# Stick-breaking attention: another order of ScalarE's two functions, and VectorE's clip and last multiply over both keys at once

**Profile.** One profiled execution on the slowest core, in us unless ns is written; L12 is line 12 of the kernel. 1 busy time (PEld: TensorE's weight loads), 2 busy tenths in 40 slices (PEclk: granted clock), 3 DMA queues, 4 the chain that ended last, 5 costly groups with the idle time before them and its releaser, 6 DMA issues.

```text
span 3063.6 us, 44860 instructions; the slowest of 8 cores (3037.3 to 3063.6 us)
## 1 busy us (share of the span) xinstructions
PE 2446.8 (80%) x13616; PEld 970.6 (32%) x13616; DVE 1877.9 (61%) x3277; ACT 1666.8 (54%) x1885; POOL 339.0 (11%) x428
## 2 busy tenths in 40 slices
PE   4688878867777677767775656899999989899999
PEld 2343333332222222222221111344434434344444
DVE  5877767772999999999999998331313132232311
ACT  5575757652899899989997998211111111111110
POOL 2211111100000000000002000202020212122100
PEclk9899989868899989989997898999999999999999
DMA  7401111001000000000016000748382938373653
GB/s 209 108 29 41 48 35 46 22 12 24 1 1 1 11 1 1 1 11 1 1 26 126 1 1 13 131 85 147 66 162 73 158 84 142 85 129 97 110 104 82
DMA packets 66757, 185.86 MB, mean 61 GB/s; under 512 B 6112, under 2 KB 18400, under 8 KB 66528
## 3 DMA queue, kind: packets, MB, share of 16 engines
q0 software_dynamic: 39200, 110.64, 21.7%
q1 hardware_dynamic: 27328, 72.37, 7.3%
HBM read 268.44 MB, written 20.97 MB: 94 GB/s over the span
## 4 chain that ended last, share of the span: by engine, by line
PE 52%; ACT 21%; issue 12%; DVE 7%; DMA 6%; ACTq 0%; POOLq 0%; DVEq 0%; SPq 0%; POOL 0%
ACT E L688 11%; PE pz L588 10%; PE po L569 4%; DMA ring<-wgu 4%; PE pz L447 4%; PE po L574 4%; PE pc L569 4%; PE pc L574 4%; PE po L303 4%; ACT X L703 3%; PE pz L540 3%; PE pz L338 2%; PE po L477 2%; PE pz L413 1%; PE po L498 1%
## 5 line engine op out<-in xcount | busy, mean ns | idle before, releaser
L688 ACT ACTIVATE E<-pz 128x2048 bf16<-128x2048 f32 (+1 forms) x288 | 513.4, 1783 | 19.0 <-PE po L477 10.6
L891 DVE TENSOR_TENSOR E<-E,X 128x1024 bf16<-128x1024 bf16 (+1 forms) x576 | 380.9, 662 | 0.4 <-ACT X L703 0.4
L694 ACT ACTIVATE L<-L 128x1024 bf16<-128x1024 bf16 (+1 forms) x288 | 291.1, 1011 | 89.6 <-DVE L L922 84.6
L588 PE MATMUL pz<-Wd,actT 128*128 128x512 bf16 x1408 | 306.3, 379 | 1.1 <-DVE actT L994 1.1
L461 PE MATMUL pc<-L,sl 128*128 128x512 bf16 (+1 forms) x512 | 201.1, 393 | 116.4 <-ACT X L703 114.7
L703 ACT ACTIVATE X<-pc 128x1024 bf16<-128x1024 f32 (+1 forms) x288 | 278.5, 967 | 12.3 <-PE pc L463 9.5
L646 ACT ACTIVATE expS<-pz 128x768 bf16<-128x768 f32 (+1 forms) x192 | 178.4, 930 | 180.9 <-PE pz L338 180.4
L899 DVE TENSOR_SCALAR E<-E 128x1024 bf16<-128x1024 bf16 (+1 forms) x576 | 215.3, 416 | 71.7 <-ACT E L688 66.2
L994 DVE TENSOR_TENSOR actT<-po,sg 128x512 bf16<-128x512 f32 x88 | 60.9, 692 | 293.8 <-PE po L574 293.8
L463 PE MATMUL pc<-L,tri 128*128 128x512 bf16 (+1 forms) x576 | 224.1, 400 | 4.1 <-ACT X L703 4.0
L1110 POOL DMA_DIRECT2D ring<-wgu x176 | 95.8, 544 | 1147.3 <-PE pc L574 579.5
(11 more groups left out here) (129 smaller groups left out, 3818.5 us busy)
## 6 DMA issues: line engine op xcount, KB each, us to landing
ring<-wgu POOLq DMA_DIRECT2D x176, 512.0 KB, 5.9
xs<-x SPq DMA_DIRECT2D x32, 512.0 KB, 5.8
cs<-rope SPq DMA_DIRECT2D x32, 512.0 KB, 3.9
xf<-x SPq DMA_DIRECT2D x32, 512.0 KB, 8.5
out<-xf SPq DMA_DIRECT2D x32, 512.0 KB, 2.6
Wp<-w_pairs POOLq DMA_DIRECT2D x8, 768.0 KB, 9.4
Wd<-w_down POOLq DMA_DIRECT2D x2, 2816.0 KB, 41.7
oA_d<-oAt POOLq DMA_DIRECT2D x32, 128.0 KB, 2.2
```

The lines of the kernel that those rows point to most:

```text
L588: ins = e.matmul(banks[ny % 2], lhsT=actT[:, fc, blk(b4)], rhs=Wd[:, fc, ts(half)], start=(fc == 0), stop=(fc == NFC - 1))
L688: e.activation(out=E2[t % 5][:, :, :, q0:512], in_=pz[:, :, :, q0:512], func=AF.Exp).then_inc(a_E, 1)
L694: e.activation(out=L2[t % 3][:, :, q0:512], in_=L2[t % 3][:, :, q0:512], func=AF.Ln, bias=1.0, scale=1.0).then_inc(a_sp, 1)
L891: e.tensor_tensor(out=E, in0=E, in1=X2[t % 2][:, :, q0:512], op=ALU.mult).then_inc(d_A, 1)
```

**Old kernel.**

- median of 3 runs: 3068.79 us (3054.73 to 3221.1)
- profiled execution: 3065.15 us; span of its slowest core 3063.6 us
- busy: PE, ACT, DVE: 2446.8 us (80%), 1666.8 us (54%), 1877.9 us (61%)
- E, `L688`, ACT, 288: 513.4 us
- L, `L694`, ACT, 288: 291.1 us, idle before it 89.6 us
- X, `L703`, ACT, 288: 278.5 us, idle before it 12.3 us
- multiply by X, `L891`, DVE, 576: 380.9 us
- clip, `L899`, DVE, 576: 215.3 us, idle before it 71.7 us

**Computes.**

```python
def one_block(args):
    qblk, bidx = args
    z = jnp.einsum('bhqd,bhkd->bhqk', qblk, k) * scale
    causal = (kpos[None, :] < qpos[:, None])[None, None]
    log_beta = jax.nn.log_sigmoid(z)
    log_keep = jnp.where(causal, jax.nn.log_sigmoid(-z), 0.0)
    suffix = lax.cumsum(log_keep, axis=3, reverse=True) - log_keep
    a = jnp.where(causal, jnp.exp(log_beta + suffix), 0.0)
    return jnp.einsum('bhqk,bhkd->bhqd', a, v)
```

**Change tried.** ScalarE issues X of block t-2 ahead of L of block t-1. VectorE clips both keys in one instruction and multiplies both by X in one, X being read twice with a stride of zero; what stood between other instructions in two halves stands in one place. The semaphore counts follow.

```diff
@@ pe_program, o(t)
-            e.wait_ge(d_A, 2 * (t + 1))
+            e.wait_ge(d_A, t + 1)
@@ act_program, X(t)
-                e.wait_ge(d_A, 2 * (t - 1))
+                e.wait_ge(d_A, t - 1)
@@ act_program
         for t in range(NS + 2):
             if t < NS:
                 E(t)
+            if 0 <= t - 2 < NS:
+                X(t - 2)
             if 0 <= t - 1 < NS:
                 L(t - 1)
-            if 0 <= t - 2 < NS:
-                X(t - 2)
@@ dve_program
-        def A(t, b):
+        def A(t):
...
-            E = E2[t % 5][:, b, :, q0:512]
+            E = E2[t % 5][:, :, :, q0:512]
             e.wait_ge(a_X, t + 1)
-            e.tensor_tensor(out=E, in0=E, in1=X2[t % 2][:, :, q0:512], op=ALU.mult).then_inc(d_A, 1)
+            e.tensor_tensor(out=E, in0=E, in1=X2[t % 2][:, :, q0:512].unsqueeze(1)
+                            .to_broadcast([128, 2, 2, 512 - q0]), op=ALU.mult).then_inc(d_A, 1)
 
         def EG(t):
...
-            for b in range(2):
-                e.tensor_scalar(out=E[:, b, :, q0:512], in0=E[:, b, :, q0:512], scalar1=EMAX, scalar2=None,
-                                op0=ALU.min).then_inc(d_c, 1)
+            e.tensor_scalar(out=E[:, :, :, q0:512], in0=E[:, :, :, q0:512], scalar1=EMAX, scalar2=None,
+                            op0=ALU.min).then_inc(d_c, 1)
+            e.wait_ge(d_c, t + 1)
             if J >= 2 * G:
-                e.wait_ge(d_c, 2 * t + 2)
                 ev = E[:, :, :, q0:q0 + 256]
...
                 e.wait_ge(d_M, diag_upto[t + 1])
-            else:
-                e.wait_ge(d_c, 2 * t + 1)
...
             e.tensor_scalar(out=F2[:, :, q0:512], in0=E[:, 0, :, q0:512], scalar1=1.0, scalar2=None,
                             op0=ALU.add).then_inc(d_F, 1)
-            A(t - 3, 0)
-            e.wait_ge(d_c, 2 * t + 2)
+            A(t - 3)
             e.wait_ge(d_F, t + 1)
             e.tensor_tensor(out=E[:, 1, :, q0:512], in0=F2[:, :, q0:512], in1=E[:, 1, :, q0:512],
                             op=ALU.mult).then_inc(d_B, 1)
-            A(t - 3, 1)
             e.wait_ge(d_B, t + 1)
...
             e.tensor_tensor(out=L2[t % 3][:, :, q0:512], in0=E[:, 0, :, q0:512], in1=E[:, 1, :, q0:512],
                             op=ALU.add).then_inc(d_G, 1)
```

**After the run.** The edit cost 1.1% of the run time.

The changed kernel is slower: ratio to the kernel before 1.0108, 95% interval 1.0086 to 1.0129, about 33 us. The medians over 10 runs each are 3103.42 us (3085.64 to 3269.59) and 3066.18 us; they hold executions in which one die ran at a lower clock whatever the kernel, which the ratio leaves out. The profiled execution took 3085.64 us, its span is 3084.1 us.

The account below looks back on a forecast made before the run. VectorE was taken to bound the stage alone: 3.74 + 0.24 = 3.98 us a block, the pace of today, plus about 7 us over 288 blocks for remaining waits, giving 3075 us, range 3030 to 3110.

Parts of the forecast that it names:

- VectorE then bounds the stage alone: Claim that after the change VectorE, at 3.98 us a block, sets the stage's pace and its pauses fill the freed wait.
- The pause between product and sum: On VectorE, the sum right behind the product it reads: 0.86 us instead of 0.60, so +0.26 us a block.
- The pause between clip and add: On VectorE, the add waits for the whole clip: about +0.10 us, in four blocks of five.
- What the wide forms save: On VectorE, one start each of clip and multiply, at most 0.09 us each: about -0.1 us together.
- VectorE's own time of a mean block: VectorE's time per block without its waits for the clip's input: 3.74 us, plus net 0.24, giving 3.98 us.
- The balance: VectorE's added time against its freed wait: 3.98 us a block, the pace of today, plus about 7 us over 288 blocks.
- the wait for E: VectorE's wait for its clip's input, 25.6 us per 100 blocks before; forecast to be filled by pauses, a few waits remaining.
- the wait of ScalarE's logarithm for the sum: On ScalarE, 23.3 us per 100 blocks, expected to go; alone that would let the stage run at about 3.75 us a block.

**Why the prediction came out nearly right, and which term was too small.**

Forecast was no change, 3075 us and 3030 to 3110 us, by this argument: the new order on ScalarE takes away its wait for VectorE's sum, VectorE's wide instructions put pauses between instructions that depend on each other, VectorE thereby bounds the stage alone, and the two cancel. Its sum was VectorE's own 3.74 us a block plus a net 0.24 for the wide instructions, 3.98 us, and 7 us over the whole stage for waits that stay. Measured: 3103.42 us median, ratio 1.0108 (1.0086 to 1.0129). The time lay in the range; the change is not nothing, but 33 us slower.

**The main cause.** The changed kernel is slower because VectorE pauses for its own results: idle 103.9 us ahead of add and sum, where it was 12.9. The halves of the clip and of the multiply were what stood between an instruction and the next one that reads its output. With the halves joined, 0.17 us stand idle between clip and add and again between product and sum, and the overlap of 0.09 us between neighbours is lost as well. In an unmasked block that no other engine delays, VectorE needs 3.80 us instead of 3.42. With only the wide instructions and ScalarE's old order the kernel took 3117.71 us, ratio 1.0175, 54 us slower than before; VectorE's idle time ahead of clip, add and sum was 54 us longer there too. With the multiply alone put back in halves the changed kernel took 3063.81 us (ratio 0.9982, 39 us less than the whole change), with the clip alone in halves 3068.32 us (ratio 1.0017, 28 us less), and each time the pause that belongs to it was gone from the trace.

**The new order is not at fault.** Alone, with VectorE's halves kept, it took 3050.56 us, ratio 0.9937 (0.9915 to 0.9958), 19 us less than before. The sum of the parts, +54 - 19 = +35 us, agrees with the measured +33 within the intervals. The stages of the profiled executions do not add up as well: +50 and -17 us alone, and +20 together.

**Step by step.**

- "VectorE then bounds the stage alone": right. Its wait for ScalarE's exponential fell from 71.7 to 12.9 us, and its share of the chain that ended last rose from 7% to 16%.
- The pause between product and sum, put at 0.26 us a block from the masked blocks: right. It is 0.25 us (0.85 from start to start against 0.60).
- The pause between clip and add, put at 0.10 us, in four blocks of five: this is the term that was too small; it is 0.17 us. It was read from the idle time between clip and mask, 2.1 us over 20, and that pause stays 0.10 us after the change too (6.7 us over 64 masks). But the add is held by two semaphore waits where the mask is held by one (that this makes the difference is not shown). From clip to add the wide form takes 0.18 us more than the two halves did (0.86 against 0.68), and the start that it saves is already inside that.
- What the wide forms save, put at 0.1 us together: the multiply saves 0.07 and the clip nothing beside its pause. Net 0.25 + 0.18 - 0.07 = 0.36 us in an unmasked block (0.38 from clip to clip).
- VectorE's own time of a mean block, forecast to go from 3.74 to 3.98 us: nearly right. The stage without VectorE's wait ahead of the clip was (1142.6 - 71.7) / 288 = 3.72 us a block and became (1162.8 - 12.9) / 288 = 3.99, which is +0.27 where +0.24 had been set.
- The balance: the forecast set VectorE's own time at +69 us (0.24 x 288) and the wait for E at -67 (74 by 25.6 us over 100 blocks, 7 left). In the profiled stages they were +79 and -59 us, together the 20 us by which the stage grew (3.97 to 4.04 us a block). So both terms missed by 8 to 10 us, the same way. (The forecast's two terms make +2; it said +7, taking 3.98 us for the pace of today.) The other 13 of the 33 us are in executions of which there is no trace, and stay open.
- That the wait of ScalarE's logarithm for the sum would go, and alone would let the stage run at about 3.75 us a block: half right. With the order alone the wait did go (84.6 to 3.2 us), but the stage ran at 3.91 (1125.4 us from its first exponential to its last, over 288). A wait of 91.6 us appeared ahead of X, which had 12.3, for TensorE's sums and for VectorE's multiply to free X's buffer. With a third buffer for X that second half vanished and the logarithm's wait returned (3.2 to 41.5 us), for about 6 us of time, within the noise. ScalarE and VectorE pass each block back and forth, each is over nine tenths busy (with the order alone 91% and 93% of the stage), and taking away one wait here moved it to the next handover. What would be needed beyond that to turn these waits into time was not tried.

On the Trainium skill: "VectorE: DVE Perf Modes", section "Rules for kernel authors", says of chained VectorE operations that the drain behind each happens regardless and to "Minimize op *count*, not sems". In this case the count did not decide: one wide multiply does take 1.14 us from its start to the next instruction's where two took 1.21, but 576 instructions fewer, with the dependent ones now side by side, cost 54 us. The section "The DRAIN you can't avoid" of the same page gives a measurement of eight copies in which a semaphore after each cost nothing; here an instruction that waits for its neighbour starts 0.25 us later than one that need not (0.85 against 0.60 us), and the measurement decides for this kernel.

**What to carry to other kernels.**

Before joining two instructions on a nearly full engine, look at what stood between them: if it separated a producer from its consumer on the same engine, the joined form saves one start (0.07 us here) and exposes a pause (0.18 to 0.25 us here), and in this kernel keeping a half as filler was worth more than the count. Look for such pauses in the idle time that an engine spends waiting for itself; the busy time shows the opposite (1877.9 to 1869.4 us, and the kernel slower). When two engines hand work back and forth and both are over 90% busy, do not price a wait that you remove at its full length: of 81 us here, 19 came back as time.

**What the runs showed of the hardware that was not expected.**

The pause behind an instruction's own neighbour was not of one size: 0.10 us between clip and mask (6.7 us over 64), 0.17 between clip and add, mask and add, product and sum, whatever the operation and the number of elements. The mask has one semaphore wait ahead of it, the add and the sum have two. The chain that ended last in the window from 1300 to 1310 us of the kernel after shows the two waits (`L901` and `L908`, DVEq is VectorE's sequencer) between the clip's end and the add's start, one behind the other: 0.05 us until the first is passed, 0.07 more until the second, and 0.04 until the add starts (start, duration, what):

```profile
1305.16 0.61 DVE E L899
1305.77 0.03 issue
1305.80 0.02 DVEq L901
1305.82 0.05 issue
1305.87 0.02 DVEq L908
1305.89 0.05 issue
1305.93 0.06 DVE F L909
```

That the second wait, which had long been met, lengthens the pause is a reading of this trace (0.17 - 0.07 would be the mask's 0.10); a kernel without it was not run.

Reading X twice with a stride of zero cost VectorE nothing that shows: the wide multiply's 1.22 us for 2048 elements, against 0.69 for 1024, is less than double. A wide multiply without the repetition was not run.
